# The MLP reads x times the norm weight and rstd joins relu's pass; unit 6's heads run one after the other

## The chip, the cores and the metric

One Trainium2 chip, all eight cores, one sequence of the batch on each; the cores do not talk to one another. The metric is the device time in microseconds (us) of the slowest core.

## The reference

```python
for i in range(DEPTH):                       # 2 layers, x: (8, 2048, 1024) float32
    h = rms_norm(x, norm_mix[i])
    x = x + (dilated_attention_mixer(h, ...) if i % 2 == 0 else short_conv_mixer(h, ...))
    h = rms_norm(x, norm_mlp[i])             # x * rsqrt(mean(x*x) + EPS) * g
    a = jax.nn.relu(h @ w_up)                # w_up: (1024, 4096)
    x = x + (a * a) @ w_down
return rms_norm(x, final_norm)
```

The attention has 15 heads of 64 in three groups of five: window 128 without dilation, 512 with dilation 4, 2048 with dilation 16, each query seeing 64 keys to either side in its residue class. Queries and keys go through an RMS norm and rotary. The groups' outputs are weighted by their softmax denominators. The convolution mixer is gated, with a depthwise convolution of width 3. In the MLP norm, rstd is one number for a position and does not depend on the channel; relu(r z) = r relu(z) for positive r, so it can be multiplied in after the up matmul.

## The kernel before, in words

**Layout.** x is held transposed, channels on the 128 partitions (8 blocks), positions in four tiles of 512 columns (`tt`). Matmuls are bf16 into float32 PSUM, which has eight banks of 512 columns. Activations of one norm lie in `hT`.

**The order.** Each operation is recorded with what it reads and writes, a cost and a priority (`p.pri`); some may run on one of two or three engines (a list of alternatives). `schedule` walks through time with these costs and picks for each engine the ready operation of the lowest priority number. What it picks is the fixed order of each engine's queue. The tables at the top (`UNITS`, `FILL`, `AHEAD`, `PRI_P`, `PRI_R`, `PRI_V`, `PRI_F`) set the priorities of projections, rotary steps, values and attention. Each engine then runs its own queue in order, with semaphore waits.

**Attention.** It goes in eight units. Units 0 to 5 have two heads each (on rows 0 to 63 and 64 to 127), three in `UNITS` order of the first pairs of the groups and three of the second pairs. Unit 6 has the fifth heads of groups 1 and 2, each with passes of its own, and unit 7 the fifth head of group 0. A unit is made of these steps:

- `proj`: q and k of the unit, 8 matmuls of 512 columns a tile; `vproj`: values of a group.
- `unit_rope`: `rope_a` squares q and k and sums them by head on TensorE, ScalarE makes the rstd from it (Ln, then Exp), and `rope_b` applies table and rstd on VectorE. For most units the rstd goes as one compact tile through DRAM and comes back broadcast (queue SP). For the units in `PEB` (line 583) TensorE sums with a block matrix `bd64` instead, so that each sum comes out broadcast: 8 matmuls (4 in unit 7), each followed by Ln and Exp on ScalarE over 512 columns, in two banks by turns.
- `attention`: score steps (TensorE into two banks, then an Exp of 1024 columns on ScalarE, then the mask). Up to unit 4 VectorE multiplies by a 0/1 mask. From unit `PMU` = 5 on, a bias of -30000 is added by two matmuls of 512 columns ahead of each step's scores; two DMAs put the bias in the mask's place. Then output passes (`out_mms`): values and denominators, and `evacuate`, which copies the outputs out and adds the denominators up in `dtot`.
- `finalize`: the reciprocal of the denominators (Ln, Exp) and its product with the outputs.

In unit 6 `run` takes the two heads' steps in turns; group 2's head uses banks 0 and 1 for its outputs, and GpSimd clears `dtot` first. A score step of one head covers four key tiles (group 1 and unit 7: two bias matmuls and four of 256 columns) or eight (group 2: two and eight of 128, read with a step of 16 columns).

**Output projection and MLP.** `wo_mm` makes a projection tile from 6 matmuls (units 0 to 5) and 2 more (6 and 7); `add_x` adds it to x. `norm_x(1, ...)` then squares x (ScalarE or VectorE), sums the eight blocks on GpSimd (`square_sum`), takes one matmul with ones, Ln and Exp, and writes x times weight times rstd to `hT` by eight VectorE passes (`norm_to_hT`, line 507). In `mlp` an up tile is 8 matmuls, relu on ScalarE from PSUM (line 1037) and the square on GpSimd; a down tile is 8 matmuls and `add_x`. The four up tiles of the last position tile run together, block by block (`inter`, line 1023). The same holds for layer 1 with `norm_x(3, ...)` after the convolution. The norms for the convolution (2) and the output (4) are not touched.

## Time and profile before

| | |
|---|---|
| median of 3 runs | 1493.54 us (1493.02 to 1493.84) |
| the profiled execution | 1493.02 us, span 1491.5 us (core 7; cores from 1488.4 to 1491.5) |
| mean granted TensorE clock, cores | 0.983 to 0.986 |
| TensorE busy | 1458.1 us, 98% of the span, 7243 matmuls |
| VectorE, ScalarE, GpSimd busy | 631.0, 491.2, 527.4 us |
| DMA | 94.50 MB, mean 63 GB/s |

Busy time says how long an engine had an instruction under way. Idle time of an engine that is not the bottleneck costs nothing; what matters is where TensorE waits, and at which clock it runs. Line numbers are those of the kernel before. Most operations are recorded through helpers, so that line 354 is every matmul, 365 most ScalarE activations, 370 every two-operand pass and 386 every DMA. `arena` is the one SBUF tensor, `psum` the one PSUM tensor.

### The profile page before, as it was taken

To read this page: it belongs to the slowest core of one execution; us is meant where nothing else is said; L and a number is where in the kernel's file an instruction comes from. 1 tells how busy PE (TensorE), PEld (TensorE's weight loads), DVE (VectorE), ACT (ScalarE), POOL (GpSimd) and SP (SyncE) were. 2 spreads that over 40 slices of the span, in tenths; PEclk is the share of its full clock that TensorE was granted. 3 is DMA by queue.
4 is the path that set the end of the run, shared out by engine and by line. 5 is a ranking of instruction groups with operands and counts; after the bars stand their busy time and mean duration, and the time that the engine had idled before them with its cause. 6 is when DMAs were issued, how large, how long until landed. Compare 5 with 4: busy or idle time off the path is not lost.

```text
span 1491.5 us, 20081 instructions; the slowest of 8 cores (1488.4 to 1491.5 us)
## 1 busy us (share of the span) xinstructions
PE 1458.1 (98%) x7243; PEld 676.7 (45%) x7243; DVE 631.0 (42%) x806; ACT 491.2 (33%) x778; POOL 527.4 (35%) x494
## 2 busy tenths in 40 slices
PE   5999999999999999999999999999999999999996
PEld 2566444333444444444444444444444444444444
DVE  3744788459423023023039534459322032032058
ACT  3565678443310310310333433334300301301333
POOL 5100001146720621621666322356611612612552
PEclk9999999599999999999999999999999999999998
DMA  9943445620520411411311323311322323213015
GB/s 257 193 91 84 100 122 178 160 30 9 76 29 11 74 29 19 67 29 26 53 22 20 50 38 50 57 29 29 57 29 39 46 29 46 40 29 53 5 51 176
DMA packets 61040, 94.50 MB, mean 63 GB/s; under 512 B 4000, under 2 KB 41232, under 8 KB 58896
## 3 DMA queue, kind: packets, MB, share of 16 engines
q0 software_dynamic: 52416, 69.47, 27.5%
q1 hardware_dynamic: 8528, 23.75, 5.2%
q8 instruction: 60, 0.98, 0.3%
q14 instruction: 36, 0.29, 0.1%
HBM read 127.44 MB, written 8.50 MB: 91 GB/s over the span
## 4 chain that ended last, share of the span: by engine, by line
PE 96%; DVE 1%; issue 1%; ACT 1%; DMA 1%; POOL 0%; DVEq 0%; ACTq 0%; POOLq 0%
PE psum L354 96%; DVE arena L373 1%; DMA arena<-xT 1%; ACT arena L365 0%; DVE arena L370 0%; ACT arena L380 0%; POOL arena L386 0%; ACT arena L490 0%; ACT arena L843 0%; DVEq L319 0%; DVEq L251 0%; ACTq L251 0%; ACT arena L581 0%; ACT psum L365 0%; DVE arena L491 0%
## 5 line engine op out<-in xcount | busy, mean ns | idle before, releaser
L354 PE MATMUL psum<-arena 128*128 128x512 bf16 (+5 forms) x7243 | 1458.1, 366 | 22.4 <-ACT arena L490 14.7
L354 PEld LDWEIGHTS psum<-arena 128*128 128x128 bf16 (+2 forms) x7243 | 676.7, 101 | 803.6 <-issue 112.2
L370 DVE TENSOR_TENSOR arena<-arena,psum 128x512 f32<-128x512 f32 (+1 forms) x388 | 264.4, 687 | 744.1 <-PE psum L354 740.0
L370 POOL TENSOR_TENSOR arena<-arena 128x512 bf16<-128x512 bf16 (+2 forms) x393 | 449.2, 1147 | 314.8 <-ACT arena L365 140.0
L365 ACT ACTIVATE arena<-psum 128x512 bf16<-128x512 f32 (+1 forms) x310 | 205.1, 669 | 629.7 <-PE psum L354 612.1
L373 DVE SCALAR_TENSOR_TENSOR arena<-arena 128x512 bf16<-128x512 f32 (+2 forms) x232 | 222.5, 1002 | 11.0 <-ACT arena L365 6.2
L370 DVE TENSOR_TENSOR arena<-arena 128x2048 bf16<-128x2048 bf16 (+4 forms) x127 | 115.5, 952 | 24.1 <-ACT arena L365 14.9
L386 POOL DMA_DIRECT2D arena<-wdn x16 | 12.5, 783 | 319.4 <-PE psum L354 319.4
L380 ACT CAST arena<-psum 128x512 bf16<-128x512 f32 (+2 forms) x146 | 84.6, 584 | 93.5 <-PE psum L354 91.4
L475 ACT ACTIVATE arena<-arena 128x512 f32<-128x512 f32 x112 | 70.5, 631 | 130.9 <-DVE arena L370 128.9
L365 ACT ACTIVATE arena<-arena 128x512 f32<-128x512 f32 (+2 forms) x84 | 53.9, 658 | 63.6 <-DVE arena L370 49.2
L382 DVE CAST arena<-psum 128x512 bf16<-128x512 f32 (+2 forms) x30 | 21.5, 718 | 57.0 <-PE psum L354 56.9
L386 POOL DMA_DIRECT2D arena<-wqk x8 | 7.4, 928 | 88.3 <-PE psum L354 88.3
L380 ACT COPY arena<-psum 128x512 f32<-128x512 f32 x35 | 20.5, 586 | 32.7 <-PE psum L354 32.6
L386 POOL DMA_DIRECT2D arena<-wup x16 | 15.0, 938 | 34.9 <-PE psum L354 30.6
L581 ACT ACTIVATE arena<-arena 128x1024 bf16<-128x1024 bf16 x25 | 26.3, 1058 | 2.1 <-DVE arena L382 0.7
L365 ACT ACTIVATE arena<-psum,arena 128x512 f32<-128x512 f32 (+1 forms) x28 | 18.8, 671 | 20.2 <-PE psum L354 20.1
L386 POOL DMA_DIRECT2D arena<-wo x8 | 4.3, 542 | 53.2 <-PE psum L354 53.2
L386 POOL DMA_DIRECT2D arena<-xT x16 | 12.0, 776 | 25.9 <-DVE arena L370 13.5
L386 POOL DMA_DIRECT2D arena<-bias x2 | 1.2, 624 | 51.6 <-DVE arena L370 51.6
L490 ACT ACTIVATE arena<-arena 128x512 bf16<-128x512 f32 (+1 forms) x30 | 13.9, 526 | 7.7 <-DVE arena L370 6.4
L491 POOL TENSOR_TENSOR arena<-arena 128x512 bf16<-128x512 f32 x8 | 9.6, 1210 | 18.6 <-DMA arena<-xT 18.6
(20 smaller groups left out, 48.9 us busy)
## 6 DMA issues: line engine op xcount, KB each, us to landing
arena<-xT POOLq DMA_DIRECT2D x16, 1024.0 KB, 9.7
arena<-wup POOLq DMA_DIRECT2D x16, 1024.0 KB, 9.0
arena<-wdn POOLq DMA_DIRECT2D x16, 1024.0 KB, 11.8
arena<-arena SPq DMA_DIRECT2D x14, 512.0 KB, 4.4
arena<-scr SPq DMA_DIRECT2D x14, 512.0 KB, 6.3
arena<-win POOLq DMA_DIRECT2D x8, 768.0 KB, 7.4
outT<-arena SPq DMA_DIRECT2D x24, 256.0 KB, 2.4
arena<-wqk POOLq DMA_DIRECT2D x7, 512.0 KB, 10.5
```

The lines of the kernel that those rows point to most:

```text
L354: i = e.matmul(o, lhsT=l, rhs=r, start=s0, stop=s1, skip_group_check=True)
L365: return p.op("act", lambda e: e.activation(out=out, in_=in_, func=func, **kw), R, W, c_act(n, ps) + (0.09 if scale is not None and not is ...
L370: return p.op(eng, lambda e: e.tensor_tensor(out=out, in0=in0, in1=in1, op=op), R, W, cost)
L373: return p.op("dve", lambda e: e.scalar_tensor_tensor(out=out, in0=in0, scalar=scalar, in1=in1, op0=op0, op1=op1), R, W, c_dve(n, False) + ...
L380: alts.append(("act", lambda e: e.copy(out=out, in_=in_), c_act(n) + more))
L382: alts.append((e_, lambda e: e.tensor_copy(out=out, in_=in_), c_dve(n, False) + more))
L386: return p.op(eng, lambda e: e.dma_start(out=out, in_=in_), R, W, 1.3 if eng == "sp" else 1.0, chan=chan, fill=fill, nbytes=nbytes)
L475: p.op([("act", lambda e, o=o, i=xa: e.activation(out=o, in_=i, func=AF.Square), c_act(n, False)), ("dve", lambda e, o=o, i=xa: e.tensor_t ...
L490: alts = [("act", lambda e, o=o, i=xa: e.activation(out=o, in_=i, func=AF.Square), c_act(n, False)), ("dve", lambda e, o=o, i=xa: e.tensor ...
L491: ("dve", lambda e, o=o, i=xa: e.tensor_tensor(out=o, in0=i, in1=i, op=ALU.mult), c_dve(n, False))]
L581: ("act", lambda e, o=sq.ap[:, sl], i_=rw.ap[:, sl]: e.activation(out=o, in_=i_, func=AF.Square), c_act(1024, False))], None, [rw.r(*rr)], ...
```

## The change

The MLP: after each residual add, `gain_to_hT` writes x times the norm weight to `hT`, on ScalarE or VectorE; `rstd_tile` makes rstd on its own, four tiles `mrs`, with the sum of squares in a buffer of its own instead of `hT`. The up matmuls are followed by one VectorE pass, max(z, 0) times rstd, and a square that may run on ScalarE or GpSimd. `inter` is taken out.

The attention: unit 6's heads run one after the other, with the same two banks for outputs as all units, and without the clearing of `dtot`. The units of the second pairs come in another order, the bias takes the mask's place one unit earlier (`PMU` 4), unit 6's q/k statistics go by `bd64` as unit 7's do (`PEB` 6), and all priority tables have other numbers.

```diff
-UNITS = [(0, 0), (1, 0), (2, 0), (2, 1), (1, 1), (0, 1)]
-PMU = 5
-FILL = 'v11 v10 p1 v20 v21 p2 p3 p4 p5 p6 p7'.split()
+UNITS = [(0, 0), (1, 0), (2, 0), (1, 1), (0, 1), (2, 1)]
+PMU = 4
+FILL = 'v11 v10 p1 v20 p2 v21 p3 p4 p5 p6 p7'.split()
...
-PEB = [7]
+PEB = 6
...
+        def rstd_tile(gidx, tt):
+
+            square_sum(gidx, lambda c: xs(tt, c, 0, 512), tt * 512, 512, 7, True)
+            rs, rr = mrs[tt].ap, mrs[tt].r()
+            ACT(rs, PS(7), AF.Ln, [PR(7), sm.r()], [rr], 512, bias=eps_ap)
+            ACT(rs, rs, AF.Exp, [rr], [rr], 512, scale=-0.5, ps=False)
+
+        def gain_to_hT(gidx, tt, c):
+            xa, xr = xs(tt, c, 0, 512)
+            o, r_ = h_ap(c, tt * 512, 512), h_r(c, tt * 512, 512)
+            gn = sm.ap[:, S_GN + gidx * 8 + c:S_GN + gidx * 8 + c + 1]
+            p.op([("act", lambda e: e.activation(out=o, in_=xa, func=AF.Copy, scale=gn), c_act(512, False) + 0.09),
+                  ("dve", lambda e: e.tensor_scalar(out=o, in0=xa, scalar1=gn, scalar2=None, op0=ALU.mult),
+                   c_dve(512, False))], None, [xr, sm.r()], [r_], None)
...
-            if u in PEB:
+            if u >= PEB:
...
-                p.op("pool", lambda e, a=dtots[1].ap: e.memset(a, 0.0), [], [dtots[1].r()], 2.5)
-                run(attention(6, 1, [(0, 4, q_, k_)], False, dtots[1], [pO]),
-                    attention(6, 2, [(1, 4, q_, k_)], False, dtots[1], [(0, 1)]))
+                attention(6, 1, [(0, 4, q_, k_)], True, dtots[1])
+                attention(6, 2, [(1, 4, q_, k_)], False, dtots[1])
             else:
-                run(attention(7, 0, [(0, 4, q_, k_)], False, dtots[1], [pO, (0, 1)]))
+                attention(7, 0, [(0, 4, q_, k_)], False, dtots[1])
...
                 add_x(tt, oc, 0, 512, b)
+                gain_to_hT(1, tt, oc)
             p.pri = 8000 + 10 * tt + 5
-            norm_x(1, tt, 0, 512, norm_to_hT)
+            rstd_tile(1, tt)
...
-                            ACT(r.ap, PS(b), AF.Relu, [PR(b)], [r.r()], 512)
+                            STT(r.ap, PS(b), 0.0, mrs[tt].ap, ALU.max, ALU.mult, [PR(b), mrs[tt].r()], [r.r()], 512)
                             lo = fc * 2048 + tt * 512
-                            TT("pool", aT[i].ap[:, lo:lo + 512], r.ap, r.ap, ALU.mult, [r.r()],
-                               [aT[i].r(lo, lo + 512)], 512)
+                            a_, ar = aT[i].ap[:, lo:lo + 512], aT[i].r(lo, lo + 512)
+                            p.op([("act", lambda e, o=a_, i_=r.ap: e.activation(out=o, in_=i_, func=AF.Square),
+                                   c_act(512, False)),
+                                  ("pool", lambda e, o=a_, i_=r.ap: e.tensor_tensor(out=o, in0=i_, in1=i_, op=ALU.mult),
+                                   0.2 + 0.0019 * 512)], None, [r.r()], [ar], None)
```

Three places of the queues show what the tables and the new code do. The first is TensorE's queue around the first output-projection tile (`wo_mm`, the row of six matmuls of 512 columns). Of the other rows, pairs of 64- and 128-row matmuls are one-head output passes (values and denominators), of 256 columns in group 1, 128 in group 2, and 64 to 256 in unit 7; two of 512 and four of 256 are a score step of unit 7. Before:

```order
L354 MATMUL psum<-arena 64x64
L354 MATMUL psum<-arena 128x64
L354 MATMUL psum<-arena 128x512 x6
L354 MATMUL psum<-arena 64x256
L354 MATMUL psum<-arena 128x256
```

With the change:

```order
L354 MATMUL psum<-arena 128x512 x8
L354 MATMUL psum<-arena 128x256 x4
L354 MATMUL psum<-arena 64x128
L354 MATMUL psum<-arena 128x128
L354 MATMUL psum<-arena 64x128
L354 MATMUL psum<-arena 128x128
L354 MATMUL psum<-arena 64x128
L354 MATMUL psum<-arena 128x128
L354 MATMUL psum<-arena 64x128
L354 MATMUL psum<-arena 128x128
L354 MATMUL psum<-arena 128x512 x6
```

The first tile (six of the eight matmuls of 512 columns) now stands ahead of a score step of unit 7, and group 2's last passes stand between the projection tiles; in all there are six such tiles ahead of the closed block of projection and MLP matmuls, for three before.

The second is TensorE's queue at the start of unit 6 (two of 512 and four of 256: a score step of group 1; two of 512 and eight of 128: one of group 2; `64x64 x4` to `64x256 x12`: the last passes of a two-head unit). Before:

```order
L354 MATMUL psum<-arena 128x512 x2
L354 MATMUL psum<-arena 128x256 x4
L354 MATMUL psum<-arena 128x512 x2
L354 MATMUL psum<-arena 128x128 x8
L354 MATMUL psum<-arena 64x64 x4
L354 MATMUL psum<-arena 64x192 x4
L354 MATMUL psum<-arena 64x256 x12
```

With the change:

```order
L354 MATMUL psum<-arena 128x512 x2
L354 MATMUL psum<-arena 128x256 x4
L354 MATMUL psum<-arena 128x512 x3
L354 MATMUL psum<-arena 128x256 x4
L354 MATMUL psum<-arena 128x512 x2
L354 MATMUL psum<-arena 128x256 x4
L354 MATMUL psum<-arena 64x128 x16
L354 MATMUL psum<-arena 128x512 x3
L354 MATMUL psum<-arena 128x128 x8
```

The group-2 step came second in the unit and now comes fifth; unit 7's statistics (single matmuls of 512 columns, inside the `x3`) and output passes of unit 5 stand between.

The third is ScalarE's queue in the last two-head units (`128x1024`: a score step's Exp; `psum<-psum,arena`: Ln of the q/k statistics; `arena<-psum 128x512`: their Exp). Before, in unit 5:

```order
L365 ACTIVATE arena<-psum 128x1024 x2
L365 ACTIVATE psum<-psum,arena 128x512 x2
L365 ACTIVATE arena<-psum 128x512
L365 ACTIVATE arena<-psum 128x1024 x2
L380 CAST arena<-psum 128x512
L365 ACTIVATE arena<-psum 128x512
```

With the change, in units 4 and 5:

```order
L365 ACTIVATE arena<-psum 128x1024
L380 CAST arena<-psum 128x512
L365 ACTIVATE psum<-psum,arena 128x512 x2
L365 ACTIVATE arena<-psum 128x512 x2
L365 ACTIVATE arena<-psum 128x1024
L365 ACTIVATE psum<-psum,arena 128x512 x2
L365 ACTIVATE arena<-psum 128x512 x2
L365 ACTIVATE arena<-psum 128x1024
```

The 16 passes of unit 6's statistics now stand between the Exps of these units, up to four between two.

## Rows read from the trace of the kernel before

**Rows 1.** Page: TensorE's busy time, and the clock granted to it in 40 slices.

```profile
PE 1458.1 (98%) x7243; PEld 676.7 (45%) x7243; DVE 631.0 (42%) x806; ACT 491.2 (33%) x778; POOL 527.4 (35%) x494
...
PEclk9999999599999999999999999999999999999998
```

**Rows 2.** Chain of waits in order of time: start, us, engine and line, instructions.

```profile
302.76 1164.30 PE psum L354 x5386
```

**Rows 3.** Busy time by stretch, core 7: stretch and length, each engine (instructions), TensorE's clock, DMA.

```profile
242.40:256.10 13.70, 11.10 (x119) 4.91 (x117) 11.26 (x12) 13.17 (x18) 3.50 (x5) 1.00 0.88 243
256.10:259.70 3.60, 3.60 (x21) 1.54 (x15) 3.40 (x4) 2.40 (x4) 0.75 (x1) 1.00 1.02 386
259.70:263.10 3.40, 3.40 (x26) 1.63 (x24) 1.40 (x2) 1.83 (x3) 0.00 (x0) 0.50 1.04 322
263.10:266.50 3.40, 3.40 (x18) 1.71 (x18) 0.86 (x2) 1.33 (x2) 0.41 (x1) 1.00 0.84 255
266.50:296.00 29.50, 29.50 (x103) 10.81 (x102) 15.56 (x21) 12.96 (x16) 3.40 (x6) 0.50 0.55 121
296.00:300.60 4.60, 4.60 (x14) 1.43 (x13) 0.00 (x0) 0.58 (x1) 0.00 (x0) 0.50 0.51 205
...
368.90:1467.00 1098.10, 1098.10 (x5108) 499.52 (x5107) 376.11 (x475) 276.95 (x458) 449.07 (x411) 1.00 0.26 40
```

**Rows 4.** The same for one stretch on cores 0 and 5, in this order.

```profile
268.00:294.00 26.00, 26.00 (x89) 9.33 (x88) 14.47 (x20) 11.94 (x15) 2.51 (x4) 0.50 0.55 125
...
268.00:294.00 26.00, 26.00 (x90) 9.34 (x88) 13.16 (x18) 12.96 (x16) 2.50 (x4) 0.50 0.64 130
```

**Rows 5.** Single steps of TensorE as stretches, core 7, columns as in rows 3.

```profile
164.89:166.99 2.10, 2.10 (x18) 1.16 (x18) 0.69 (x1) 1.00 (x2) 0.00 (x0) 1.00 0.98 238
171.68:172.25 0.57, 0.57 (x17) 0.48 (x17) 0.16 (x1) 0.41 (x1) 0.00 (x0) 1.00 0.48 149
256.14:257.69 1.55, 1.55 (x11) 0.48 (x7) 1.52 (x2) 1.33 (x3) 0.00 (x0) 1.00 1.02 394
272.50:274.48 1.98, 1.98 (x7) 0.52 (x7) 0.27 (x1) 1.81 (x3) 0.00 (x0) 0.50 0.64 263
257.69:260.27 2.58, 2.58 (x11) 1.19 (x10) 2.41 (x3) 1.02 (x1) 0.75 (x1) 0.89 1.01 373
265.35:267.91 2.56, 2.56 (x12) 1.18 (x11) 1.92 (x2) 0.00 (x0) 0.55 (x1) 0.73 0.43 100
284.56:287.28 2.72, 2.72 (x10) 0.93 (x9) 1.56 (x3) 0.11 (x1) 0.00 (x0) 0.50 0.56 82
306.31:307.97 1.66, 1.66 (x9) 0.81 (x8) 0.00 (x0) 1.26 (x3) 0.85 (x1) 1.00 0.00 0
280.88:282.61 1.73, 1.73 (x10) 0.91 (x10) 1.25 (x2) 1.56 (x3) 0.00 (x0) 0.50 1.22 183
264.11:265.35 1.24, 1.24 (x9) 0.77 (x9) 0.00 (x0) 1.02 (x1) 0.00 (x0) 1.00 1.10 320
296.00:298.68 2.68, 2.68 (x9) 0.74 (x8) 0.00 (x0) 0.58 (x1) 0.00 (x0) 0.50 0.86 348
310.16:311.45 1.29, 1.29 (x7) 0.59 (x6) 1.02 (x2) 1.03 (x3) 0.00 (x0) 1.00 1.17 183
```

**Rows 6.** Groups by line and shape: count, busy us, mean ns, idle before.

```profile
L370 POOL TENSOR_TENSOR arena<-arena 128x512 bf16<-128x512 bf16 x288 | 308.8, 1076 | 231.9 <-ACT arena L365 140.0 <-DVE arena L373 91.4
L370 DVE TENSOR_TENSOR arena<-arena,psum 128x512 f32<-128x512 f32 x372 | 258.8, 699 | 744.1 <-PE psum L354 740.0 <-ACT arena L380 3.5
...
L373 DVE SCALAR_TENSOR_TENSOR arena<-arena 128x512 bf16<-128x512 f32 x128 | 146.3, 1192 | 6.4 <-ACT arena L365 6.2
```

**Rows 7.** The same for ScalarE alone, 242.4 to 256.1 us.

```profile
L365 ACT ACTIVATE arena<-psum 128x1024 bf16<-128x1024 f32 x8 | 8.1, 1059 | 0.5 <-PE psum L354 0.5
...
L365 ACT ACTIVATE arena<-psum 128x512 bf16<-128x512 f32 x3 | 2.1, 685 | 0.0
L365 ACT ACTIVATE psum<-psum,arena 128x512 f32<-128x512 f32 x3 | 2.0, 696 | 0.0
```

More of the change, by code:

```diff
@@ L25 @@
 CELL = 64
[L27 to L40 removed]
+UNITS = [(0, 0), (1, 0), (2, 0), (1, 1), (0, 1), (2, 1)]
+PMU = 4
+FILL = 'v11 v10 p1 v20 p2 v21 p3 p4 p5 p6 p7'.split()
+AHEAD = [6, 1, 6, 1, 0, 1, 3, 5]
+PRI_P = [-50, 950, 1950, 2950, 3950, 4950, 5950, 6950]
+PRI_R = [-150, -100, 900, 2300, 2900, 4950, 4900, 6650]
+PRI_V = [0, 800, -140]
+PRI_F = [6900, 7900]
+PEB = 6
 PS_BASE = 1 << 20
@@ L458, in build_nc, with square_sum @@
         ni = [0]
+        mrs = [B(U_V + 11264 + 1024 * i, 1024, True) for i in range(4)]
         nsq = {lo: [B(U_V + lo + 1024 * i, 1024, True) for i in range(5)] for lo in (2048, 14336)}
+        sbf = [B(U_V + 7168 + 512 * i, 512) for i in range(2)]
         nq = [0, 0]
-        def square_sum(gidx, src, c0, n, bank):
+        def square_sum(gidx, src, c0, n, bank, own=False):
             bufs = nsq[14336 if gidx == 4 else 2048]
@@ L478, in square_sum @@
                 if c:
-                    d, dr = (h_ap(0, c0, n), h_r(0, c0, n)) if c == 7 else (acc.ap[:, 0:n], acc.r(0, n))
+                    d, dr = (acc.ap[:, 0:n], acc.r(0, n)) if c < 7 else (h_ap(0, c0, n), h_r(0, c0, n))
+                    if c == 7 and own:
+                        b = sbf[nq[0] % 2]
+                        d, dr = b.ap, b.r()
                     TT("pool", d, acc.ap[:, 0:n], o, ALU.add, [acc.r(0, n), r_], [dr], n)
-            MMS([(PS(bank, 0, n), onesN, h_ap(0, c0, n), True, True)], [CR1, h_r(0, c0, n)], [PR(bank)])
+            MMS([(PS(bank, 0, n), onesN, d, True, True)], [CR1, dr], [PR(bank)])
         def norm_tile(gidx, src, c0, n, bank, out_fn, pool=False, on_pe=True, after=0):
@@ L655, in mask_ap, with attention @@
             return bass.AP(tensor=base.tensor, offset=base.offset, ap=[list(base.ap[0])] + dims)
-        def attention(u, g, lanes, first, dtot, rings):
+        def attention(u, g, lanes, first, dtot):
             D = DILS[g]
@@ L882, in v_tiles @@
             return [lambda kt=kt: one(kt) for kt in sorted(range(16), key=lambda k: k % (4 if g == 1 else 16))]
-        def run(*steps):
-            live = list(steps)
-            while live:
-                live = [g for g in live if next(g, g) is not g]
         def unit_att(u):
@@ L899, in unit_att @@
                 g, pr = UNITS[u]
-                run(attention(u, g, [(0, 2 * pr, q_, k_), (1, 2 * pr + 1, q_, k_)], u % 3 == 0, dtots[0], [pO]))
+                attention(u, g, [(0, 2 * pr, q_, k_), (1, 2 * pr + 1, q_, k_)], u % 3 == 0, dtots[0])
                 if u % 3 == 2:
@@ L1022, in mlp @@
                         bks = [main.next() for _ in range(4)]
-                        inter = pr == 0 and i == 0 and tt == 3
-                        if inter:
-                            for kc in range(8):
-                                MMS([(PS(bks[fc]), W[:, kc, fc * 128:(fc + 1) * 128], h_ap(kc, tt * 512, 512),
-                                      kc == 0, kc == 7) for fc in range(4)],
-                                    [wb.r(), h_r(kc, tt * 512, 512)], [PR(b) for b in bks])
                         for fc in range(4):
                             b = bks[fc]
-                            if not inter:
-                                MMS([(PS(b), W[:, kc, fc * 128:(fc + 1) * 128], h_ap(kc, tt * 512, 512),
-                                      kc == 0, kc == 7) for kc in range(8)],
-                                    [wb.r()] + h_all(tt * 512, 512), [PR(b)])
+                            MMS([(PS(b), W[:, kc, fc * 128:(fc + 1) * 128], h_ap(kc, tt * 512, 512),
+                                  kc == 0, kc == 7) for kc in range(8)],
+                                [wb.r()] + h_all(tt * 512, 512), [PR(b)])
                             r = rb_[ri[0] % 3]
                             ri[0] += 1
-                            ACT(r.ap, PS(b), AF.Relu, [PR(b)], [r.r()], 512)
+                            STT(r.ap, PS(b), 0.0, mrs[tt].ap, ALU.max, ALU.mult, [PR(b), mrs[tt].r()], [r.r()], 512)
                             lo = fc * 2048 + tt * 512
-                            TT("pool", aT[i].ap[:, lo:lo + 512], r.ap, r.ap, ALU.mult, [r.r()],
-                               [aT[i].r(lo, lo + 512)], 512)
+                            a_, ar = aT[i].ap[:, lo:lo + 512], aT[i].r(lo, lo + 512)
[3 more added lines that the diff above has]
+                                   0.2 + 0.0019 * 512)], None, [r.r()], [ar], None)
                 for k, (tt, lo, n) in enumerate(tiles if pr == 3 else [(t_, 0, 512) for t_ in range(4)]):
```

13 lines of the change are left out of this document (3 added, 10 removed).

## Prediction

> **What bounds the kernel now.** I read the page first. TensorE (PE) is busy for 98% of the span [rows 1], so the question of every edit is whether it changes PE's work, PE's waits or PE's clock; what another engine saves is worth nothing by itself. The chain of waits then shows where waits can be: from 302.76 us on, one unbroken piece of 1164.30 us is PE's [rows 2]. That piece holds the end of attention, the output projection and both MLPs up to the last down tiles. Then the granted clock: one slice, the eighth, stands at 5 tenths [rows 1]. The table of stretches places it [rows 3]. The reader is to see four things there. From 242.40 to 256.10 us, the scores and outputs of the last two-head unit, PE waits 13.70 - 11.10 = 2.60 us and ScalarE is busy for 13.17 of 13.70 us, so ScalarE bounds that stretch. From 256.10 us units 6 and 7 run, each pass with one head. The clock falls at 259.70, comes back for 3.40 us, and is at 0.50 from 266.50 to 300.60 us. In that time PE never waits (29.50 of 29.50, 4.60 of 4.60). And the clock returns 4.6 us after the first output-projection tile. On cores 0 and 5 it is the same [rows 4]. So the only places where this change can move time are the end of attention (its waits and its half clock) and whatever new wait it makes in the 1164 us that have none.
>
> **The change part by part.** *The MLP.* Before, 256 relu passes on ScalarE and 256 squares on GpSimd (1076 ns [rows 6]) follow the up matmuls; now 256 VectorE passes from PSUM, and all 256 squares stand on ScalarE. An up tile takes PE 8 matmuls; 5108 matmuls in 1098.10 us [rows 3] are 0.215 us each, so 1.72 us a tile. The new VectorE pass is not in the trace. Its nearest rows are the add from PSUM, 699 ns, and the slowest three-operand pass, 1192 ns [rows 6]; I take 0.75 us, as PSUM is the source. Both ends are below 1.72 us and the tile's PSUM bank is one of seven, so both cost nothing, and GpSimd's 256 x 1.08 = 275 us saved gain nothing. This cover ends only if the pass took over 1.72 us: each 0.1 us above would cost 256 x 0.1 = 26 us. *The MLP norms.* x times the weight goes to hT as each tile's residual is done, and rstd is wanted only by the evacuation. That shortens the way into the MLP, where PE has no wait to lose [rows 2]: 0. The eight-chain order for the last tile (`inter`) goes for the same 0: hT is written some 0.7 us [rows 6] after each residual add, 20 us ahead of that tile's use (12 up tiles x 1.72).
>
> *Biases on PE from unit 4.* The order of group 2's second pair and group 0's second pair changes, and unit 4 and 5 both add the mask as bias matmuls. PE's order counts 5943 matmuls of 512 columns for 5935: 8 x 0.215 = **+1.7 us** of PE work.
>
> *Unit 6's q/k statistics on PE.* The same matmul count, but 16 ScalarE passes (Ln and Exp, 685 to 696 ns [rows 7]) for two, without the trip through DRAM. They stand among the score Exps of units 4 and 5. ScalarE's load from unit 4's first score to unit 6's: before, 8 Exps took 8.1 us busy, 6 passes of this kind 4.1, and all else 1.0 of the 13.17 [rows 3, 7]. Now it is 12 Exps at 1.01, 16 passes at 0.68 and about 1.0 for the rest: 24.0 us. PE's work there: unit 5's 11.1 us of before [rows 3] now as unit 4; four two-head steps of group 2 at 1.05 (two took 2.10) plus 0.43 of bias each, 5.9; their four outputs at 0.57, 2.3 [rows 5]; one projection tile of 8 matmuls, 1.7; and the rest of the statistics, 8 x 0.22 = 1.8. Together 22.8 us. Where ScalarE had 2.1 us more than PE, it now has 1.2 more. PE's waits there should stay near the 2.6 us of before: I take 0, with -1.5 (they shrink with that surplus) and +7 (unit 6's 16 passes wait for one another through the two banks that they share, so that 14 x 0.69 less 2.6 us is uncovered) as ends.
>
> *Unit 6's heads one after the other, and projection tiles between.* Half clock is paid per kind of step. At 0.50 and at 1.00, core 7 took [rows 5]: a one-head score step of group 1 1.98 and 1.55 us; its output pass 2.72 and (unit 7's, of the same size) 1.66; an output pass of group 2 1.73 and 1.24; a projection tile 2.68 and 1.29; a one-head score step of group 2 about the same at both, 2.56 and 2.58. In the half clock of before lie 6 score steps (2.6 us of surcharge), 4 passes of group 1 (4.2), 3 of group 2 (1.5), unit 7's first pass (1.1), one projection tile (1.4) and, an estimate from the 3.4 us at 0.50 in the two-head passes [rows 3], 1 us in the first dip: **11.8 us**. Now the order in PE's queue changes twice. Group 1's head comes first, then group 2's. Before, the first group-2 step, the 8 narrow matmuls at 257.69, is second in the unit; the clock fell next. Now these two steps come fifth and sixth, some 8 us later. And six projection tiles stand among unit 6's and 7's last passes, for three before; ahead of the first of them lie 9 score steps for 10, 5 output passes of unit 6 for 7, and none of unit 7's. If the clock falls in the group-2 steps and returns as before after the first projection tile, the half clock holds 3 passes of group 1 (3.2), 4 score steps (1.7), one pass of group 2 (0.5), a projection tile (1.4): **6.8 us**. The difference is **-5.0 us**. Ends: it falls with unit 6's first step, adding 2.5 (-2.4); it returns only when projection tiles stand without passes between, adding 5 x 1.39 + 3 x 0.49 + 4 x 1.06 = 12.7 (+7.8).
>
> *Queues.* The mask's DMA on GpSimd's queue moves one unit ahead, behind unit 3's last mask; PE has two projection tiles (2 x 1.72 us) and four outputs before it wants it, about what it had before. SP loses three DMAs. GpSimd's reloads of x wait for the same buffers. Each 0. The end of the kernel is untouched: 0.
>
> **Sum:** +1.7 + 0 - 5.0 = -3.3 us on the profiled execution's 1493.0 (span 1491.5), 1489.7; the median of the runs is 0.5 above that execution: **1490.2 us**. About 0.2%, 3 us, is what a measurement of this kernel tells from no change, so the forecast sits on that bound.
>
> **The rivals.** *A, ScalarE becomes the bound of units 4 and 5 (slower).* The 16 passes in front of the Exps make PE wait: +7 us instead of 0. For it: ScalarE was the bound in the same kind of stretch (13.17 of 13.70). Against it: PE has 11.7 us more work there too. It decides once PE waits over 6 us there. With 1.7 and -5.0 + 2.5 (waits that bring the fall of the clock forward), 1493.5 + 7 + 1.7 - 2.5 = 1499.7; half as many waits, 1496.2. Chance 0.18. *B, the half clock is as long as before.* One-head passes still fill that stretch, and what runs ahead of them changes little: between +1.7 and -1 us, 1493.8 on average. For it: on each core looked at the fall follows unit 6's start. Chance 0.25. *C, no half clock.* The full clock lasts through units 6 and 7: 1493.5 + 1.7 - 11.8 = 1483.4. For it: core 7 recovered once, at 263.10. Against it: 29.5 us at 0.50 with PE busy throughout. Beside it stands a rule of the Trainium skill ("TensorE: Matmul & The Clock Gate", Why this matters for your kernels): avoid idle gaps between bursts and the clock stays up. By that rule a stretch without waits would not be slow, and C would be the case whenever the 2.6 us of waits shrink; the stretch from 266.50 us, slow without a wait, speaks against it. Chance 0.12. *D, the MLP's cover fails*, VectorE's pass above 1.72 us: 1520 or more; no row is near it, below 0.01. What the change says of the MLP it does; that this is worth nothing is part of every case.
>
> **How the numbers follow.** The forecast has 0.45; its own range is 1487 to 1493, two thirds of it below 1490.5 (faster by over 0.2%). A gives slower nearly whole, B mostly no change, C faster. Faster: 0.30 + 0.12 + 0.03 = 0.45. Within 0.2%: 0.15 + 0.17 + 0.01 = 0.33. Slower: 0.17 + 0.05 = 0.22. The range from 1483.5 to 1498 reaches C's value and takes in the half of A below it; what it leaves out is half of A and part of C.
>
> **What would show it.** PE's chain from the output projection to the end is again one piece of some 1160 us, with no wait on VectorE; a wait there proves the MLP's term wrong. POOL's busy time falls by about 275 us. PE's matmuls are 7251. Between unit 4's first score step and unit 6's, PE waits between 1 and 4 us; over 6 is A. The clock is at 0.50 for about 20 us, for 37.5 on core 7 before; over 30 is B, none is C. The forecast is wrong in its main step if the half clock starts in units 4 or 5 or outlasts the first projection tile by over 5 us.

## The result and the profile after

The changed kernel is slower: 1499.11 us (median of 4 runs, 1498.11 to 1501.89) against 1493.69 (1493.02 to 1494.82) for the kernel before on the same chip. The ratio is 1.0038, 95% interval 1.0021 to 1.0056, or 3 to 8 us. The forecast was 1490.2, with a range up to 1498.0.

The page of the changed kernel, core 3 (span 1496.9 us), answers to [rows 1]; the two groups under it are the new passes of the MLP (count, then busy us and mean ns):

```profile
PE 1458.8 (97%) x7251; PEld 675.9 (45%) x7251; DVE 774.9 (52%) x1050; ACT 517.0 (35%) x800; POOL 256.0 (17%) x237
...
PEclk9999999699999999999999999999999999999999
...
L1045 ACT ACTIVATE arena<-arena 128x512 bf16<-128x512 bf16 x256 | 161.5, 631 | 608.5 <-DVE arena L373 608.5
L373 DVE SCALAR_TENSOR_TENSOR arena<-psum,arena 128x512 bf16<-128x512 f32 x256 | 176.9, 692 | 262.2 <-PE psum L354 260.1
```

TensorE is as busy as before, with the 7251 matmuls that were counted; GpSimd lost 271 us; the eighth slice stands at 6 tenths, not 5. So the 5 us are neither more work nor, on balance, a slower clock. They are waits. By stretch (core 3, columns as in rows 3; the last number but two is the clock):

```profile
257.20:269.30 12.10, 12.08 (x77) 5.16 (x78) 7.07 (x8) 7.70 (x11) 2.24 (x3) 1.00 0.74 264
269.30:293.20 23.90, 22.25 (x71) 7.86 (x70) 14.74 (x18) 14.29 (x19) 3.80 (x6) 0.50 0.73 181
293.20:313.70 20.50, 18.50 (x98) 8.87 (x96) 9.48 (x15) 7.31 (x11) 1.64 (x2) 1.00 0.31 73
313.70:320.50 6.80, 5.98 (x15) 1.64 (x14) 3.88 (x7) 2.12 (x4) 0.00 (x0) 0.50 0.81 126
320.50:372.90 52.40, 52.40 (x214) 18.63 (x214) 40.80 (x56) 28.13 (x43) 34.72 (x26) 1.00 0.00 1
372.90:1015.00 642.10, 641.96 (x2974) 290.74 (x2973) 309.02 (x423) 179.32 (x284) 120.91 (x105) 1.00 0.26 40
1015.00:1046.00 31.00, 28.79 (x132) 12.80 (x133) 28.72 (x34) 14.00 (x21) 19.26 (x16) 1.00 0.06 7
```

The second column (TensorE busy) taken from the first (length) is what TensorE waits: 1.65, 2.00 and 0.82 us between 269 and 321 us, in units 6 and 7, and 2.21 us at the entry of layer 1's MLP. The clock is at half in two stretches, and the second begins after the waits of the third row. What TensorE waited for, in units 6 and 7 (total, times, longest):

```profile
PE psum L354 <- DVE arena L370: 2.6, 4, 1.5
PE psum L354 <- DVE arena L382: 1.6, 1, 1.6
PE psum L354 <- ACT arena L380: 0.8, 1, 0.8
```

Lines 380 and 382 are the copy of an output bank in `evacuate`, line 370 is its sum of the denominators, and for 0.61 us, just ahead of unit 6's first score, the last pass of the rotary step. The banks' share is 4.5 us. The chain of waits shows both places in order of time (start, us); before, it was one piece of 1164.30 us here [rows 2]:

```profile
303.65 0.68 DVE arena L382
304.33 0.61 DVE arena L370
305.08 2.28 PE psum L354 x12
...
308.06 0.68 DVE arena L370
...
308.87 2.28 PE psum L354 x12
...
316.04 698.81 PE psum L354 x3196
...
1024.63 0.69 DVE arena L370
...
1026.65 0.69 DVE arena L370
...
1028.68 0.69 DVE arena L370
...
1044.39 1.27 POOL arena L370
...
1045.80 418.68 PE psum L354 x1939
```

In unit 7 TensorE does one block's passes (2.28 us), then stands until copy and sum have freed the two banks. In layer 1 VectorE's residual adds come 2.02 us apart, though a tile's 8 matmuls take 1.72; VectorE's groups of that stretch (1015 to 1046 us) say why:

```profile
L479 DVE TENSOR_TENSOR arena<-arena 128x512 f32<-128x512 f32 x14 | 16.9, 1207 | 2.1 <-DVE arena L370 1.7
L370 DVE TENSOR_TENSOR arena<-arena,psum 128x512 f32<-128x512 f32 x15 | 10.1, 675 | 0.0
```

The squares (line 479 of the changed kernel) now stand on VectorE and take 1207 ns each; one square and one add are 1.88 us. In the kernel before, ScalarE made 14 of the 16 squares between 1010 and 1046 us.

This table is worked out from the traces: us in each part of the program, mean over the six cores whose trace holds every matmul (unit 6 = its first score, MLP 0 = its first up matmul). Waits are those from just ahead of unit 6's first score to MLP 0; half clock is all of it from 240 us to MLP 0.

```
kernel              to unit 6  unit 6   waits  half   MLP 0   conv    MLP 1    span
                               to MLP 0        clock          mixer   to end
before                 256.9    111.7    0.2   35.3   442.9   221.9   457.3   1490.7
after                  256.1    114.8    5.1   27.3   442.9   223.6   457.6   1495.0
e_mlp_only             257.6    111.8    0.5   34.7   442.9   223.6   458.0   1493.9
e_mlp_n3act            257.0    112.0    0.5   34.1   442.9   221.8   456.5   1490.2
e_att_only             257.5    115.1    5.1   27.3   442.9   221.8   456.9   1494.2
e_n3act                257.0    115.9    5.1   30.2   442.9   221.8   456.4   1494.0
e_rings                256.8    115.1    4.3   29.0   442.9   223.6   458.2   1496.6
e_act                  256.1    114.4    5.1   26.2   442.9   221.8   456.9   1492.1
e_rings_act            257.1    110.2    1.8   22.8   442.9   221.9   456.6   1488.7
e_run6                 256.3    116.8    6.0   35.3   442.9   221.9   456.4   1494.3
e_pmu5                 259.3    122.0    7.0   50.0   442.9   221.9   457.9   1504.0
e_dummy                257.6    110.6    1.6   13.7   442.9   221.9   457.2   1490.2
e_wide                 257.6     92.8    2.6    3.4   442.9   221.9   457.1   1472.3
e_wide_n3act           256.6     99.9    5.7   11.4   442.9   221.9   456.5   1477.8
e_wide_rings_act       256.4     97.6    4.8    8.0   442.9   222.1   457.1   1476.1
e_k128                 256.7     98.0    5.5   13.7   443.8   222.2   456.8   1477.5
```

The change lost 3.1 us in units 6 and 7 and 2.0 around the convolution mixer and after it, and gained 0.8 ahead of unit 6.

### The profile page after: what moved, and what is told of

It is laid out like the page before. It is cut to its first block, busy times and chain, and to the rows that moved or that the text cites. A ratio compares the mean times of both kernels' runs of the same rounds, so it can differ in the third digit from the quotient of the medians.

```text
span 1496.9 us, 20144 instructions; the slowest of 8 cores (1493.3 to 1496.9 us)
## 1 busy us (share of the span) xinstructions
PE 1458.8 (97%) x7251; PEld 675.9 (45%) x7251; DVE 774.9 (52%) x1050; ACT 517.0 (35%) x800; POOL 256.0 (17%) x237
## 4 chain that ended last, share of the span: by engine, by line
PE 93%; DVE 2%; issue 2%; DMA 2%; POOL 1%; ACT 0%; DVEq 0%; POOLq 0%; ACTq 0%
PE psum L354 93%; DMA arena<-xT 2%; DVE arena L370 1%; DVE arena L373 1%; POOL arena L386 0%; DVE arena L382 0%; POOL arena L370 0%; ACT arena L497 0%; DVE arena L479 0%; POOL arena L498 0%; ACT arena L380 0%; DVEq L251 0%; ACT arena L365 0%; DVEq L319 0%; DVE arena L498 0%
## 5 line engine op out<-in xcount | busy, mean ns | idle before, releaser
L354 PE MATMUL psum<-arena 128*128 128x512 bf16 (+6 forms) x7251 | 1458.8, 365 | 28.8 <-ACT arena L497 16.2
L370 DVE TENSOR_TENSOR arena<-arena,psum 128x512 f32<-128x512 f32 (+1 forms) x384 | 258.8, 679 | 331.4 <-PE psum L354 327.0
L1045 ACT ACTIVATE arena<-arena 128x512 bf16<-128x512 bf16 x256 | 161.5, 631 | 608.5 <-DVE arena L373 608.5
L373 DVE SCALAR_TENSOR_TENSOR arena<-psum,arena 128x512 bf16<-128x512 f32 x256 | 176.9, 692 | 262.2 <-PE psum L354 260.1
L370 POOL TENSOR_TENSOR arena<-arena 128x512 f32<-128x512 f32 (+2 forms) x137 | 179.7, 1315 | 233.0 <-ACT arena L478 107.8
L373 DVE SCALAR_TENSOR_TENSOR arena<-arena 128x512 f32<-128x512 f32 (+2 forms) x168 | 134.7, 847 | 11.7 <-ACT arena L365 6.9
L478 ACT ACTIVATE arena<-arena 128x512 f32<-128x512 f32 x67 | 41.9, 629 | 61.7 <-DVE arena L370 61.6
L525 ACT ACTIVATE arena<-arena 128x512 bf16<-128x512 f32 x56 | 40.2, 723 | 61.8 <-DVE arena L370 61.8
L479 DVE TENSOR_TENSOR arena<-arena 128x512 f32<-128x512 f32 x53 | 55.0, 1040 | 7.2 <-DVE arena L370 5.4
L365 ACT ACTIVATE arena<-psum 128x1024 bf16<-128x1024 f32 (+1 forms) x62 | 57.0, 966 | 4.7 <-PE psum L354 4.3
L365 ACT ACTIVATE arena<-psum,arena 128x512 f32<-128x512 f32 (+1 forms) x27 | 18.1, 670 | 19.2 <-PE psum L354 18.9
```

Source lines behind the costliest of these rows:

```text
L354: i = e.matmul(o, lhsT=l, rhs=r, start=s0, stop=s1, skip_group_check=True)
L365: return p.op("act", lambda e: e.activation(out=out, in_=in_, func=func, **kw), R, W, c_act(n, ps) + (0.09 if scale is not None and not is ...
L370: return p.op(eng, lambda e: e.tensor_tensor(out=out, in0=in0, in1=in1, op=op), R, W, cost)
L373: return p.op("dve", lambda e: e.scalar_tensor_tensor(out=out, in0=in0, scalar=scalar, in1=in1, op0=op0, op1=op1), R, W, c_dve(n, False) + ...
L478: p.op([("act", lambda e, o=o, i=xa: e.activation(out=o, in_=i, func=AF.Square), c_act(n, False)), ("dve", lambda e, o=o, i=xa: e.tensor_t ...
L479: ("dve", lambda e, o=o, i=xa: e.tensor_tensor(out=o, in0=i, in1=i, op=ALU.mult), c_dve(n, False))], None, [xr], [r_], None)
```

## Experiments

Ratios are to the kernel before, from runs on the same chip, with the 95% interval.

### The two halves of the change, each alone

**e_mlp_only** is the kernel before with the MLP hunks of the diff (`gain_to_hT`, `rstd_tile`, the pass after the up matmuls, no `inter`).

> The kernel before with the MLP part of the change alone (gains in place of the norm's products, the rstd in the VectorE pass after relu, squares on ScalarE or GpSimd, no `inter`); units, tables and unit 6 as before; TensorE's order is that of the kernel before. Theory N (the new norm makes VectorE and GpSimd the bound at the entry of layer 1's MLP): TensorE shows waits of 2 to 3 us between 1000 and 1060 us behind GpSimd's adds, and the time is 2 to 3.5 us above the kernel before (ratio 1.0013 to 1.0023). Rival M (the MLP part costs nothing; what the change lost there came from the other part's different start): within 0.7 us of before.

Measured: 1.0024 (1.0015 to 1.0033), just above N's range, with 2.6 us of waits behind GpSimd's adds (line 370) between 1000 and 1060 us on core 3. Theory N holds.

**e_att_only** is the changed kernel with the MLP hunks taken back.

> The changed kernel with the MLP part of the kernel before (norm products on VectorE, relu on ScalarE, GpSimd's squares, `inter`); units, tables, bias load and units 6 and 7 as changed; TensorE's order is that of the changed kernel. Theory B (the output banks: units 6 and 7 share one pair, so each block's passes wait for the evacuation of the one before): the 5 us of waits between unit 6's first score and the first MLP tile and the second stretch at half clock stay, no wait at layer 1's entry; time 1.5 to 3.5 us above before (ratio 1.001 to 1.0023), and 2 to 3.5 us below the changed kernel. Rival M' (all of the loss sits in attention): the time of the changed kernel, within 0.7 us.

Measured: 1.0020 (1.0012 to 1.0029), the 5.1 us of waits and the second stretch at half clock unchanged, nothing at layer 1. The two halves, 0.24% and 0.20%, add up to the 0.38% of the whole within the intervals.

### Layer 1's norm on ScalarE

```diff
# square_sum, in the list of engines
-                       c_dve(n, False))], None, [xr], [r_], None)
+                       c_dve(n, False))][:1 if own and gidx == 3 else 2], None, [xr], [r_], None)
# gain_to_hT
-                   c_dve(512, False))], None, [xr, sm.r()], [r_], None)
+                   c_dve(512, False))][:1 if gidx == 3 else 2], None, [xr, sm.r()], [r_], None)
```

> The changed kernel, where ahead of layer 1's MLP alone the norm's squares and the gains have no choice of engine and run on ScalarE. Theory N: the waits of TensorE between 1000 and 1060 us (about 2.3 us on the core of the profile) go, and the time falls by 2 to 3 us (ratio to the changed kernel 0.998 to 0.9987). Rival S (ScalarE, with some 11 us of squares and gains against 13.8 us of matmuls for each tile, becomes late in turn): the waits stay with ScalarE's name on them, time the same or up to 2 us more.

Measured: 1.0015 (1.0006 to 1.0023), and no wait between 1000 and 1060 us. Busy times of 1010 to 1041 us on core 3, first the kernel before, then e_mlp_only:

```profile
1010.00:1041.00 31.00, 31.00 (x146) 13.99 (x144) 30.35 (x33) 12.67 (x22) 21.23 (x18) 1.00 0.13 22
1010.00:1041.00 31.00, 29.69 (x138) 13.14 (x137) 28.66 (x32) 13.54 (x20) 17.75 (x15) 1.00 0.00 1
```

and e_n3act:

```profile
1010.00:1041.00 31.00, 31.00 (x145) 14.03 (x144) 11.87 (x19) 23.25 (x38) 20.48 (x17) 1.00 0.12 19
```

VectorE drops from 28.66 to 11.87 us, ScalarE takes over at 23.25 of 31, and TensorE does not wait. But a full VectorE is not enough for the wait: in the kernel before it was busy for 30.35 us of the 31, and TensorE did not wait either. There it was filled by the norm's products, and the squares stood on ScalarE. In the changed kernel the squares stand on VectorE, between each residual add and GpSimd's sum, and GpSimd's sum is what TensorE waits for. The edit moves squares and gains together; no run moves the squares alone. The same edit on the MLP half alone:

> The kernel before with the MLP part of the change, and ahead of layer 1's MLP the norm's squares and the gains on ScalarE alone: attention as before. Theory N, now with the waits at layer 1's entry taken away (they fell from 3.4 to 0.56 us when this was done to the changed kernel): TensorE's waits after the first MLP tile are 0.6 us as before, and the time is that of the kernel before within 0.7 us (0.9995 to 1.0005). Rival (the fused pass or the earlier hT gives something back once its waits are gone): over 1 us below before.

Measured: 1.0001 (0.9991 to 1.0010). With that wait gone, the MLP half of the change neither costs nor gains.

### The output banks

**e_rings** gives `attention` its parameter back (`rings`, with `bo, bd = rings[(B_ + 1) % len(rings)]` after each block) and passes `[pO, (0, 1)]` for both heads of unit 6 and for unit 7.

> The changed kernel, where the output blocks of units 6 and 7 alternate again between banks 6, 7 and banks 0, 1; the heads of unit 6 still one after the other. Theory B: the waits between unit 6's first score and the first MLP tile fall from 5.1 us to under 1.5, the second stretch at half clock (6.8 us) goes with them, and the time falls by 5 to 8 us (3.5 to 4 of waits and about 3 of clock), to about 1492. Rival C (the clock falls with the one-head work, whatever the waits): the waits go, the second stretch at half clock stays, and the time falls by 3.5 to 4.5 us. Rival D (banks 0 and 1 then collide with the projection tiles and the output projection): waits of another name take their place, time within 1.5 us of the changed kernel.

Measured: 1.0032 (1.0020 to 1.0044). Its waits between 256 and 373 us, core 3:

```profile
PE psum L354 <- POOL arena L370: 4.0, 2, 2.2
PE psum L354 <- DVE arena L370: 1.4, 2, 0.8
```

The banks' waits fell from 4.5 to 0.8 us (1.4 less the 0.6 of the rotary step). In their place TensorE waits for GpSimd's adds in the first norm of the MLP. That is D's outcome (other waits, no gain), but not at D's place. The second stretch at half clock of 6.8 us is gone on all eight cores, as B said; a shorter one of 3.4 us comes with the new waits on seven of them, and the first stretch is 20.5 to 27.3 us long, for 17.1 to 23.9. With squares and gains on ScalarE ahead of both MLPs (`gidx < 4` in the diff above) it was tried with two pairs and with one:

> The changed kernel with output blocks alternating between two bank pairs in units 6 and 7, and squares and gains on ScalarE ahead of both MLPs. With the pairs alone, the waits for the banks fell (from 5.07 to 1.4 us in attention) but 2 to 4 us came back behind GpSimd's adds of the first norm tile. If those adds were late because VectorE's squares slow them (1.72 us each beside VectorE's, 1.27 without), the waits between unit 6 and the first MLP tile fall to under 2 us and the time to 1491 to 1494 (ratio 0.998 to 1.0005). Rival (the adds are late because x's tile arrives late or ScalarE now carries too much): waits of 3 us or more stay there, ratio 1.001 or more.

> The changed kernel with squares and gains on ScalarE ahead of both MLPs; output banks as changed (one pair). With one pair and ScalarE at layer 1 alone the ratio to before was 1.0015, with two pairs and ScalarE at both 0.9985. If the pairs make that difference, this kernel stays at 5.1 us of waits between unit 6 and the first MLP tile and at 1.001 to 1.002; if the lighter norm ahead of the first MLP makes it, at 0.998 to 0.9995 with waits under 3 us.

Measured: 0.9985 (0.9975 to 0.9994) with two pairs, 1.0017 (1.0007 to 1.0027) with one, which is what ScalarE at layer 1 alone gave. The waits of e_rings_act, core 3, same stretch:

```profile
PE psum L354 <- DVE arena L370: 1.4, 2, 0.8
PE psum L354 <- POOL arena L370: 0.4, 1, 0.4
```

So with a light norm the second pair is worth 0.32%, 4.8 us. Without it the norm takes that back. Neither edit shows its worth alone.

**e_run6** is e_n3act with units 6 and 7 wholly as before: `run`, heads in turns, two pairs, `memset`.

> The changed kernel with ScalarE's norm at layer 1, and units 6 and 7 as in the kernel before: unit 6's two heads in turns, each with its own pair of banks, unit 7's blocks alternating between the pairs, GpSimd's memset of the denominators; unit order, tables, bias and statistics as changed. Theory B (bank pairs): waits between unit 6's first score and the first MLP tile fall from 5.07 to under 1 us, no second stretch at half clock; the time falls by 4 to 6 us against 1496.6 (ratio 0.998 to 0.999 to before). Rival C (turns bring the group 2 steps and the half clock forward, and with it as long as before): waits fall, half clock grows to 33 to 37 us, time 1 to 3 us below 1496.6.

Measured: 1.0030 (1.0019 to 1.0041), slower where both theories had it faster; only C's half clock came as it said. On core 3 TensorE waits 3.0 us for VectorE's sums, 1.6 for GpSimd's adds and 1.3 for an Exp, and the half clock is as long as before. Among the changed tables, turns are no better than one after the other. Why the sums come late there was not followed up.

### The bias one unit later again

`PMU = 5`, on e_n3act.

> The changed kernel with ScalarE's norm at layer 1 (its ratio to before was 1.0015), and the bias on TensorE from unit 5 on instead of unit 4. The prediction's term: eight matmuls of 512 columns go, -1.7 us (ratio 1.0003 to before). Rival W (with VectorE's mask products back, unit 4's steps wait for VectorE again, as before in units 4 and 5 with 2.9 us of waits): the 0.03 us of waits between the first V projection of group 1 and unit 6 become 1 to 3 us, and the time stays or rises (1.0015 to 1.0025).

Measured: 1.0096 (1.0082 to 1.0109), 12 us above e_n3act. W named the direction and missed the size: its waits ahead of unit 6 are 5.5 us on average. The term that the expectation gives for the saving was itself too small: TensorE has 7235 matmuls for 7251, sixteen fewer and not eight (3.4 us of work), since in the changed order unit 4 is one of group 0. On core 3, 223 to 260 us:

```profile
PE psum L354 <- ACT arena L365: 1.8, 1, 1.8
PE psum L354 <- DVE arena L370: 1.6, 1, 1.6
PE psum L354 <- ACT psum L365: 1.4, 1, 1.4
PE psum L354 <- DMA arena<-bias: 0.5, 1, 0.5
```

7.0 more us of waits follow, and the half clock is 50 us in all. The priority tables were not adapted, so this is the price of the setting among these tables, not of the setting as such.

### The half clock

**e_dummy**, on the kernel before:

```diff
-                    mms.append((PS(sb + q), ident.ap, map_, True, False))
+                    mms += [(PS(sb + q), ident.ap, map_, True, False)] * (2 if nl == 1 else 1)
```

> The kernel before, where in the 12 one-head score steps each of the two bias matmuls (128 x 512, whole array) is issued twice; the second overwrites the first, so the result is the same. Added work: 12 x 2 x 0.215 = 5.2 us at full clock. Theory P (the clock falls because one-head steps use half of the array, and full-array matmuls keep it up): the half clock of 34.7 us on average shrinks by half or more, its surcharge of some 10 us with it, and the time is between 5 us below and 1 above before. Rival Q (the extra matmuls don't change what the throttle grants): half clock as long or longer, time 5 to 9 us above before (ratio 1.0035 to 1.006).

Measured: 1.0004 (0.9995 to 1.0014). The kernel has 10 one-head score steps, not the 12 of the expectation: TensorE's matmuls are 7263 for 7243, so 20 x 0.215 = 4.3 us of work were added, and not 5.2. They came back almost whole, as the half clock fell from 35.3 to 13.7 us. On core 2 (span 1483.7 us) it lasted 3.40 us:

```profile
255.70:269.90 14.20, 14.20 (x83) 6.71 (x79) 7.95 (x10) 8.99 (x14) 2.94 (x4) 1.00 1.01 332
269.90:273.30 3.40, 3.40 (x11) 0.97 (x9) 3.40 (x5) 1.21 (x3) 0.00 (x0) 0.50 1.07 146
273.30:362.60 89.30, 87.62 (x390) 34.57 (x389) 63.42 (x84) 36.51 (x54) 36.98 (x29) 1.00 0.20 44
```

**e_wide**, on the kernel before, gives the one-head output passes a value operand of 128 columns where it was 64 (cut; in group 1's head and unit 7 the last key tile, `kt` 15, stays at 64):

```diff
-                            if kind == 0:
+                            if kind == 0 and nl == 1 and (h or kt < 15):
+                                v0 = kt * 320 + slot * 64 - 64 * h
+                                mms.append((PS(bo, oc0, oc0 + nn), Vb[g].ap[:, v0:v0 + 128], pa, st0, st1))
+                            elif kind == 0:
...
```

> The kernel before, where in the one-head output passes the V operand is 128 columns wide (the head's 64 and the 64 beside them in V, whose product nobody reads) instead of 64: same number of matmuls, same streamed columns, the same time at full clock, but both halves of the array at work. Theory P (the half clock comes from half-array matmuls; doubled full-array bias matmuls cut it from 34.7 to 13.1 us on average): the half clock falls to 10 to 25 us and the time by 2 to 7 us (ratio 0.995 to 0.9987). Rival Q2 (only more full-size matmuls in time, not wider ones, keep the clock up): half clock 31 to 38 us, time within 0.7 us of before.

Measured: 0.9876 (0.9860 to 0.9891), 1476.13 us. This is 18.5 us below before, far beyond the 2 to 7 expected. The half clock is down to 3.4 us. First before, then e_wide, both core 5, from unit 6 on:

```profile
255.50:260.90 5.40, 5.40 (x48) 2.74 (x44) 4.23 (x5) 3.50 (x6) 0.75 (x1) 1.00 1.02 344
260.90:298.50 37.60, 37.60 (x137) 14.06 (x132) 17.10 (x23) 16.57 (x21) 3.81 (x6) 0.50 0.61 140
298.50:368.40 69.90, 69.64 (x296) 26.18 (x293) 51.73 (x69) 29.03 (x47) 35.51 (x26) 1.00 0.14 25
```

```profile
256.00:265.30 9.30, 9.30 (x65) 4.58 (x60) 6.65 (x7) 5.45 (x8) 1.30 (x2) 1.00 1.02 341
265.30:268.70 3.40, 3.40 (x15) 1.53 (x14) 0.97 (x2) 2.00 (x2) 0.75 (x1) 0.50 1.05 208
268.70:281.90 13.20, 10.94 (x87) 6.07 (x86) 10.59 (x16) 10.47 (x15) 1.90 (x4) 1.00 0.95 226
281.90:348.90 67.00, 66.69 (x303) 25.93 (x301) 54.48 (x74) 29.70 (x48) 36.13 (x27) 1.00 0.17 34
```

But the clock does not carry all of it. The same five passes of unit 7 (22 matmuls), at full clock in both kernels, before (core 7) and in e_wide (core 5):

```profile
306.03:310.16 4.13, 4.13 (x23) 2.23 (x23) 1.45 (x3) 1.54 (x3) 0.89 (x1) 1.00 0.34 39
```

```profile
288.20:290.18 1.98, 1.98 (x23) 1.57 (x22) 1.09 (x3) 1.63 (x4) 0.89 (x1) 1.00 0.02 8
```

The same columns in half the time: 2.15 us less. Before, 11 value matmuls (64 columns wide) stand in turns with 11 of ones (128 wide); in e_wide ten of the eleven are 128 wide too. That takes away 20 changes from narrow to wide or back, at 0.107 us each. It is the change that costs, not the narrow operand: in a two-head pass 16 narrow matmuls in a row take 0.57 us, 0.036 each [rows 5]. Units 6 and 7 have 54 pairs by the code (16, 16 and 22), of which e_wide widens 52: 104 x 0.107 = 11.2 us.

What the half clock costs can be estimated in two ways. By the spread between cores of the kernel before it is 0.32 us for each us of it (110.5 us from unit 6 to MLP 0 on core 0 with 30.7 us of half clock, 112.7 on core 7 with 37.5). By e_dummy it is 0.31: 21.6 us less half clock made up for 4.3 us of work and 1.4 us of waits, and the stretch was 1.1 us shorter. At about 0.3, 32 us less give about 9.6. Together that is 20.8 us, less 2.4 us of new waits 18.4, for the 18.9 us between the two rows of the table. The Trainium skill says of this in "TensorEngine Tiling (Array Packing)", Key Properties, that a change of the tiling mode drains TensorE; the trace fits that, with 0.107 us for a change.

On the changed kernel, with and without the two pairs:

> The changed kernel with ScalarE's norm at layer 1 (ratio 1.0015 to before, half clock 30.2 us on average) and the same wide V operand in the one-head output passes. Theory P: the first stretch at half clock (17 to 34 us) shrinks to under 15; the second one, behind the 5 us of waits for the banks, stays; time 2 to 5 us below 1496.6 (ratio 0.998 to 1.0002). Rival Q2: half clock 24 to 41 us as without it, ratio 1.001 to 1.002.

> The changed kernel with two bank pairs, ScalarE's squares and gains at both MLPs, and the wide V operand in the one-head output passes: the best of what the runs found. The wide operand took 18.5 us from the kernel before and 16 from the changed one. If the gains add: 1492.2 - 16 = 1476, down to 1474 (ratio 0.986 to 0.9885), waits between unit 6 and the first MLP tile 1.5 to 3 us, half clock under 10 us. Rival (with shorter passes VectorE's evacuations become the bound, so waits of 4 us or more come back): 1478 to 1481.

Measured: 0.9907 (0.9893 to 0.9921) and 0.9908 (0.9894 to 0.9921). The first is beyond its range as e_wide was. The second came out as the rival of its expectation: the passes became short, so that copy and sum bound again (4.8 us of waits where e_rings_act had 1.8). The half clock differs by core, 0 us on cores with a span of 1472.6 and 17.1 on those of 1479; the slowest core sets the time.

**e_k128** lets unit 7's scores read all 128 rows, with q's other rows set to zero:

```diff
+                TT("dve", a.ap[64:128], a.ap[64:128], a.ap[64:128], ALU.subtract, [a.r(half=1)], [a.r(half=1)], 2048, True)
...
-                                    kv(kb.ap[hs(h)]), qv(qb.ap[hs(h)]), not on_pe, True))
+                                    kv(kb.ap[hr(h)]), qv(qb.ap[hr(h)]), not on_pe, True))
```

> The same, and unit 7's score matmuls read all 128 rows of q and k instead of 64, with q's other 64 rows set to zero by VectorE, so that the result is the same. Theory T (a matmul of half-array shape next to one of the full array costs about 0.1 us more than its columns, at full clock as well; widening V halved an output pass, 1.66 to 0.85 us): unit 7's score step falls from about 1.55 us to 0.9 to 1.1, four steps give 2 to 2.6 us (ratio 0.9983 to 0.9987 of the kernel without it). Rival (only columns of the output side count, rows don't): score step and time unchanged within 0.7 us.

Measured: 0.9909 (0.9896 to 0.9923), no gain. T was right on what a change costs and wrong on the step. One score step of unit 7 at full clock, without a wait, in e_wide_rings_act (core 1), then in e_k128 (core 0):

```profile
281.08:282.14 1.06, 1.06 (x6) 0.40 (x6) 1.00 (x3) 1.06 (x2) 0.00 (x0) 1.00 0.99 278
```

```profile
281.34:282.21 0.87, 0.87 (x7) 0.59 (x6) 0.53 (x1) 0.56 (x1) 0.00 (x0) 1.00 0.84 311
```

The step went from 1.06 to 0.87 us: it has two changes, into the 64-row matmuls and out of them, of about 0.10 us each. The 1.55 us that the expectation started from is a step of group 1, whose columns are read with a step of 4. So four steps could give 0.8 us, and not 2 to 2.6. More waits (5.5 us for 4.8), more half clock (13.7 us for 8.0) and 0.9 us in MLP 0 stand against it.

## Why the prediction was wrong

**The MLP's pass, 0: right.** The pass takes 692 ns (0.75 was taken), a tile's matmuls 1.72 us, and the first MLP lasts 442.9 us in both kernels. The 271 us taken off GpSimd bought nothing.

**The MLP norms, 0: wrong by 2.8 us of waits** (3.4 for 0.6 from MLP 0 on). This is the second step that failed. It looked at TensorE, which had no wait, and not at VectorE, whose squares and adds now stand ahead of GpSimd's sum and must keep up with a tile each 1.72 us. Once the plan put the squares there, a square and an add took 1.88 us, and TensorE waited behind GpSimd's sum in layer 1. e_n3act and e_mlp_n3act show it. The length of a square goes with GpSimd's work: on core 3 the six that had no GpSimd instruction beside them took 679 to 693 ns, the 25 that had 0.7 us or more of one beside them 1.25 us or more, but for two of 0.87 and 0.98. That the two engines get in each other's way is what the Trainium skill states ("GPSIMD Engine Reference", Specifications: GpSimd shares its SBUF interfaces with VectorE, contended by VectorE instructions with two SBUF inputs). The durations fit it; no run takes GpSimd's adds away.

**The bias, +1.7, and the waits of units 4 and 5, 0: the count right, the waits wrong.** The 7251 matmuls are there, but the waits from the first values of group 1 to unit 6 fell from 2.9 us to 0.6 (the rotary step's), more than the end of -1.5, and rival A did not come: on core 3 TensorE is busy for 24.80 of the 25.40 us from unit 4's first score to unit 6's. The waits of before had been put down to ScalarE from core 7. On cores 1 and 5 the trace of before names the bias DMA for 2.3 us; with the bias a unit ahead this wait is gone.

**The half clock, -5.0: the place right, the length wrong.** As forecast it falls in unit 6's first group-2 steps (269.30 on core 3) and comes back 3.8 us after the first projection tile began, 17 to 24 us long. But a second stretch of 6.8 us follows the waits for the banks, on all eight cores. In all it is 8.0 us less of half clock. By the spread between cores a us of it costs 0.25 us (after: 115.6 us from unit 6 to MLP 0 on the cores with 30.7, 113.9 on those with 23.9) to 0.32 (before, above). That makes 2.0 to 2.6 us, not 5.0. The price was not the fault (11.8 us for 37.5 us of half clock is 0.31 a us); the term took 17.5 us of it away, and 8.0 went. Two of the rows that it was priced from do not show what was read: the two group-2 score steps had mean clocks of 0.89 and 0.73, so that neither stands for one level, and unit 7's pass of 1.66 us is narrower in streamed columns than group 1's (mean 224 for 256).

**The output banks: no term at all, +4.2 us of waits.** This is the main step that failed. "Unit 6's heads one after the other" was priced by the clock alone. Before, unit 6's two heads had a pair of banks each and unit 7 two pairs by turns; with that edit all blocks share one pair, and each must wait for copy and sum of the one before (0.68 + 0.61 us). With the rotary step's 0.6 the waits grew by 4.8 us; less 2.0 to 2.6 for the clock, that is 2.2 to 2.8 of the 3.1 us in the table. With two pairs and the light norm (e_rings_act) the stretch is shorter than before, 110.2 us for 111.7.

The time fell on rival A's 1499.7 by chance; nothing of A's mechanism is in the trace. The rule of the Trainium skill cited for C ("TensorE: Matmul & The Clock Gate"), that gaps bring the clock down, is half of the matter here. The second stretch does follow waits, and went with them in e_rings. The first holds without any (before: 37.60 of 37.60 us busy at 0.50 on core 5, after 5.40 us without a wait), and wider operands all but removed it. They removed the changes between narrow and wide too, so that which of the two holds the clock down stays open; taking the 64-row matmuls out of unit 7 (e_k128) did not shorten it.

## What to carry to other kernels

Price an edit by each resource it takes away, not by the one its words name: here "one after the other" also meant one pair of PSUM banks, and its 4.2 us of waits were more than the 2.0 to 2.6 us that the shorter half clock gave back. Where work that TensorE will wait for may land on an engine beside it, compare the us of that work for each tile with TensorE's us for the tile, stage by stage; a full engine whose work nobody waits for soon costs nothing. And where small matmuls of 64 columns take turns with full ones, try the wide operand: it gave 18.5 us here, more than all else in this study, for 2.4 us of new waits.

## What the runs showed of the hardware

At full clock each change between a 64-column and a 128-column operand costs 0.107 us, and each change between 64 and 128 rows about 0.10; 16 narrow matmuls in a row (two heads) cost no such price. The granted clock stood at half for 37.6 us while TensorE never waited. The half clock was 35.3 us on average with 64-column value operands and 3.4 with 128 in nearly all of them. Added full-width matmuls, 4.3 us of them, cost 0.04% (interval -0.05 to 0.14%), as the half clock fell from 35.3 to 13.7 us. A VectorE square of 512 float32 columns took 679 to 693 ns with GpSimd idle beside it, and mostly 1.25 us or more with 0.7 us of GpSimd's work, up to 1.84.
